# FFN input with the core's own tokens in columns 0 to 1023 and the two neighbours behind them

### What is the reference?

```python
# D_MODEL 2048, BATCH 2, SEQ 4096, DEPTH 1, D_FF 5632
def rms_norm(x, w):
    xf = x.astype(jnp.float32)
    y = xf * lax.rsqrt(jnp.mean(xf * xf, axis=-1, keepdims=True) + EPS)
    return (y * w.astype(jnp.float32)).astype(x.dtype)

def dwconv3(u, w, b):
    up = jnp.pad(u, ((0, 0), (1, 1), (0, 0)))
    return up[:, :-2] * w[0] + up[:, 1:-1] * w[1] + up[:, 2:] * w[2] + b
...
        # input projection, banded attention beside a gated width-3 convolution
        x = x + mixed @ w_out[l]
        h = rms_norm(x, ffn_norm_w[l])
        g = dwconv3(h @ w_gate[l], ffn_conv_w[l], ffn_conv_b[l])
        x = x + (jax.nn.silu(g) * (h @ w_up[l])) @ w_down[l]
    return rms_norm(x, final_norm_w)
```

### What does the change do?

The columns of `h2T` and of `r2bc` are put in another order: own tokens 0 to 1023, right neighbour 1024, left neighbour 1025. The copy into `h2T` becomes two ScalarE copies (1025 columns and 1), and so does the last step of `r2bc`, whose logarithm is now put down in another buffer. The up product reads from column 0 instead of 1. The gate product covers the same 1026 columns in the same three parts; its result is scaled into `gbuf` by two vector passes instead of one, one element for the left neighbour first and then all 1026 columns, so that `gbuf` is in the order of tokens again for the convolution. Per chunk that is one more small vector operation and one more count of the semaphore `f2`; `gbuf` is one element longer, which moves `abuf` and `r2bc` by 4 bytes.

```diff
-ABUF = GBUF + 4104
+ABUF = GBUF + 4108
...
-            e.wait_ge(s.f2, 5 * (c - 1) + 1)
+            e.wait_ge(s.f2, 6 * (c - 1) + 2)
...
         if c >= 1:
-            e.wait_ge(s.f2, 5 * c)
-        rg = _ranges(1, 1024)
+            e.wait_ge(s.f2, 6 * c)
+        rg = _ranges(0, 1024)
...
-        e.activation(out=m.h2T[:, dc, :], in_=m.xres[:, dc, :], func=AF.Copy,
-                     scale=par[:, P_W2 + dc:P_W2 + dc + 1]).then_inc(s.h2c, 1)
+        w2 = par[:, P_W2 + dc:P_W2 + dc + 1]
+        e.activation(out=m.h2T[:, dc, 0:1025], in_=m.xres[:, dc, 1:1026], func=AF.Copy, scale=w2)
+        e.activation(out=m.h2T[:, dc, 1025:1026], in_=m.xres[:, dc, 0:1], func=AF.Copy, scale=w2).then_inc(s.h2c, 1)
...
-    e.activation(out=m.r2bc, in_=m.r2bc, func=AF.Exp, scale=-0.5).then_inc(s.r2, 1)
+    e.activation(out=m.r2bc[:, 0:1025], in_=m.sqt[:, 1:1026], func=AF.Exp, scale=-0.5).then_inc(s.r2, 1)
+    e.activation(out=m.r2bc[:, 1025:1026], in_=m.sqt[:, 0:1], func=AF.Exp, scale=-0.5).then_inc(s.r2, 1)
...
     def chunk(c):
...
-        e.tensor_tensor(out=g.rearrange("p (a b) -> p a b", a=3, b=SEG), in0=m.thirds(GATE_BANK, 0, SEG),
+        left = (GATE_BANK + 2) * 512 + SEG - 1
+        e.tensor_tensor(out=g[:, 0:1], in0=ps[:, left:left + 1], in1=m.r2bc[:, 1025:1026], op=ALU.mult).then_inc(s.f2, 1)
+        e.tensor_tensor(out=g[:, 1:1027].rearrange("p (a b) -> p a b", a=3, b=SEG), in0=m.thirds(GATE_BANK, 0, SEG),
                         in1=m.r2bc.rearrange("p (a b) -> p a b", a=3, b=SEG), op=ALU.mult).then_inc(s.f2, 1)
...
-        e.tensor_tensor(out=a, in0=a, in1=m.r2bc[:, 1:1025], op=ALU.mult).then_inc(s.f2, 1)
+        e.tensor_tensor(out=a, in0=a, in1=m.r2bc[:, 0:1024], op=ALU.mult).then_inc(s.f2, 1)
```

More of the change, by code:

```diff
@@ L196, in __init__ @@
                     cv(ACT0 + 11264, [GRP, 512], BF16)]
-        self.gbuf = cv(GBUF, [NQ], F32)
+        self.gbuf = cv(GBUF, [NQ + 1], F32)
         self.abuf = cv(ABUF, [1024], F32)
@@ L641, in down @@
         ab = gi % 2
-        e.wait_ge(s.f2, 5 * GRP * (gi + 1))
+        e.wait_ge(s.f2, 6 * GRP * (gi + 1))
         for dc in range(16):
@@ L674, in last_down @@
         u = 0
-        e.wait_ge(s.f2, 5 * (NCH - 1) + 1)
+        e.wait_ge(s.f2, 6 * (NCH - 1) + 2)
         for p in range(len(PARTS)):
@@ L689, in last_down @@
                         if u == 0 and kc == GRP - 1:
-                            e.wait_ge(s.f2, 5 * NCH)
+                            e.wait_ge(s.f2, 6 * NCH)
                         ins = e.matmul(ps[:, bk * 512 + q * nt:bk * 512 + (q + 1) * nt], lhsT=m.wdb[b][:, kc, f0:f0 + 128],
@@ L831, in act_program @@
             e.wait_ge(s.mixn, 16)
-        e.activation(out=m.h2T[:, dc, :], in_=m.xres[:, dc, :], func=AF.Copy,
-                     scale=par[:, P_W2 + dc:P_W2 + dc + 1]).then_inc(s.h2c, 1)
+        w2 = par[:, P_W2 + dc:P_W2 + dc + 1]
+        e.activation(out=m.h2T[:, dc, 0:1025], in_=m.xres[:, dc, 1:1026], func=AF.Copy, scale=w2)
+        e.activation(out=m.h2T[:, dc, 1025:1026], in_=m.xres[:, dc, 0:1], func=AF.Copy, scale=w2).then_inc(s.h2c, 1)
     e.wait_ge(s.st2_mm, 1)
-    e.activation(out=m.r2bc[:, 0:2 * SEG].rearrange("p (a b) -> p a b", a=2, b=SEG),
+    e.activation(out=m.sqt[:, 0:2 * SEG].rearrange("p (a b) -> p a b", a=2, b=SEG),
                  in_=ps[:, 2 * 512:4 * 512].rearrange("p (a b) -> p a b", a=2, b=512)[:, :, 0:SEG], func=AF.Ln, scale=1.0 / D,
                  bias=m.epsT).then_inc(s.r2, 1)
-    e.activation(out=m.r2bc[:, 2 * SEG:NQ], in_=ps[:, 7 * 512:7 * 512 + SEG], func=AF.Ln, scale=1.0 / D,
+    e.activation(out=m.sqt[:, 2 * SEG:NQ], in_=ps[:, 7 * 512:7 * 512 + SEG], func=AF.Ln, scale=1.0 / D,
                  bias=m.epsT).then_inc(s.r2, 1)
     e.wait_ge(s.r2, 2)
-    e.activation(out=m.r2bc, in_=m.r2bc, func=AF.Exp, scale=-0.5).then_inc(s.r2, 1)
+    e.activation(out=m.r2bc[:, 0:1025], in_=m.sqt[:, 1:1026], func=AF.Exp, scale=-0.5).then_inc(s.r2, 1)
+    e.activation(out=m.r2bc[:, 1025:1026], in_=m.sqt[:, 0:1], func=AF.Exp, scale=-0.5).then_inc(s.r2, 1)
     for c in range(NCH):
-        e.wait_ge(s.f2, 5 * c + 1)
+        e.wait_ge(s.f2, 6 * c + 2)
         e.activation(out=m.abuf, in_=m.gbuf[:, 1:1025], func=AF.Identity, scale=par[:, P_FW1 + c:P_FW1 + c + 1],
                      bias=par[:, P_FB + c:P_FB + c + 1]).then_inc(s.f1, 1)
-        e.wait_ge(s.f2, 5 * c + 3)
+        e.wait_ge(s.f2, 6 * c + 4)
         e.activation(out=m.abuf, in_=m.abuf, func=AF.Silu).then_inc(s.f1, 1)
@@ L1039, in dve_program @@
     e.wait_ge(s.d_hf, 16)
-    e.wait_ge(s.r2, 3)
-    e.tensor_tensor(out=m.r2bc[:, 0:1026:1025], in0=m.r2bc[:, 0:1026:1025], in1=m.hf, op=ALU.mult).then_inc(s.r2m, 1)
+    e.wait_ge(s.r2, 4)
+    e.tensor_tensor(out=m.r2bc[:, 1024:1026], in0=m.r2bc[:, 1024:1026], in1=m.hf, op=ALU.mult).then_inc(s.r2m, 1)
     e.wait_ge(s.r2m, 1)
@@ L1052, in chunk @@
                                op0=ALU.mult, op1=ALU.add).then_inc(s.f2, 1)
-        e.wait_ge(s.f2, 5 * c + 2)
+        e.wait_ge(s.f2, 6 * c + 3)
         e.scalar_tensor_tensor(out=a, in0=g[:, 2:1026], scalar=par[:, P_FW2 + c:P_FW2 + c + 1], in1=a,
@@ L1056, in chunk @@
         e.wait_ge(s.f1, 2 * c + 2)
-        e.tensor_tensor(out=a, in0=a, in1=m.r2bc[:, 1:1025], op=ALU.mult).then_inc(s.f2, 1)
-        e.wait_ge(s.f2, 5 * c + 4)
+        e.tensor_tensor(out=a, in0=a, in1=m.r2bc[:, 0:1024], op=ALU.mult).then_inc(s.f2, 1)
+        e.wait_ge(s.f2, 6 * c + 5)
         e.wait_ge(s.up_mm, c + 1)
@@ L1174 @@
         hflag = np.empty((128, 2), np.float32)
-        hflag[:, 0] = valid[128]
-        hflag[:, 1] = valid[1153]
+        hflag[:, 0] = valid[1153]
+        hflag[:, 1] = valid[128]
         xeT = np.ascontiguousarray(xe.T).reshape(16, 128, EXT)
```

### What did one profiled run look like?

The page is one execution under the profiler, slowest core; times in us unless marked ns, Lnnn a source line. Parts: engine busy times, 40 slices in busy tenths (PEclk is TensorE's granted clock), DMA queues, the critical chain, the costliest instruction groups (busy, mean ns, idle before and its releaser), DMA issues.

```text
span 1430.9 us, 22012 instructions; the slowest of 8 cores (1427.5 to 1430.9 us)
## 1 busy us (share of the span) xinstructions
PE 1384.1 (97%) x8533; PEld 806.6 (56%) x8602; DVE 658.9 (46%) x1015; ACT 319.6 (22%) x586; POOL 121.5 (8%) x195
## 2 busy tenths in 40 slices
PE   4999999999999999999999999999999999999995
PEld 3566666666566655554455555445555445555475
DVE  3645666764633344443234444224443323444366
ACT  4533444452322311110001111001111001111221
POOL 1100000000010000000000000000000000100342
PEclk9999999999999999999999999999999999999997
DMA  9963333333766454443336443426444343940023
GB/s 227 219 104 55 59 60 53 52 60 61 220 153 99 76 105 78 75 74 60 70 66 103 78 78 64 75 47 115 74 75 76 68 80 61 172 82 16 0 89 148
DMA packets 34502, 126.16 MB, mean 88 GB/s; under 512 B 3936, under 2 KB 4064, under 8 KB 32352
## 3 DMA queue, kind: packets, MB, share of 16 engines
q0 software_dynamic: 23360, 97.30, 40.5%
q1 hardware_dynamic: 11040, 27.44, 5.6%
HBM read 213.63 MB, written 8.39 MB: 155 GB/s over the span
## 4 chain that ended last, share of the span: by engine, by line
PE 90%; DVE 3%; issue 2%; ACT 2%; DMA 2%; POOL 0%; SPq 0%; DVEq 0%; ACTq 0%; POOLq 0%
PE ps L616 22%; PE ps L636 21%; PE ps L656 16%; PE ps L490 14%; PE ps L552 8%; PE ps L691 3%; DMA arena<-xA 2%; DVE arena L1076 1%; PE ps L463 1%; PE ps L454 1%; PE ps L525 1%; PE ps L540 1%; PE ps L509 1%; PE ps L511 1%; PE ps L546 0%
## 5 line engine op out<-in xcount | busy, mean ns | idle before, releaser
L616 PE MATMUL ps<-arena 128*128 128x342 bf16 x2112 | 317.4, 308 | 0.0
L636 PE MATMUL ps<-arena 128*128 128x512 bf16 x1364 | 306.0, 381 | 2.4
L616 PEld LDWEIGHTS ps<-arena 128*128 128x128 bf16 x2112 | 206.0, 98 | 110.3
L490 PE MATMUL ps<-arena 128*128 128x342 bf16 (+1 forms) x1536 | 238.6, 310 | 0.9 <-ACT arena L735 0.9
L636 PEld LDWEIGHTS ps<-arena 128*128 128x128 bf16 x1408 | 138.0, 98 | 164.4 <-issue 0.2
L656 PE MATMUL ps<-arena 128*128 128x512 bf16 x1035 | 227.3, 379 | 1.1
L846 ACT ACTIVATE arena<-arena 128x1024 f32<-128x1024 f32 x44 | 54.6, 1241 | 606.7 <-DVE arena L1048 606.7
L490 PEld LDWEIGHTS ps<-arena 128*128 128x128 bf16 x1536 | 146.4, 98 | 69.6 <-issue 1.1
L656 PEld LDWEIGHTS ps<-arena 128*128 128x128 bf16 x1056 | 103.3, 98 | 124.7
L1048 DVE TENSOR_TENSOR arena<-ps,arena 128x1026 f32<-128x1026 f32 x44 | 54.0, 1227 | 207.7 <-PE ps L616 207.5
L1071 DVE TENSOR_TENSOR arena<-ps,arena 128x512 f32<-128x512 f32 x96 | 66.4, 692 | 156.5 <-PE ps L656 151.3
(11 more groups left out here) (98 smaller groups left out, 915.9 us busy)
## 6 DMA issues: line engine op xcount, KB each, us to landing
arena<-w_gate POOLq DMA_DIRECT2D x44, 512.0 KB, 5.1
arena<-w_up POOLq DMA_DIRECT2D x44, 512.0 KB, 5.1
arena<-w_down POOLq DMA_DIRECT2D x16, 1408.0 KB, 11.6
arena<-w_in POOLq DMA_DIRECT2D x32, 512.0 KB, 5.2
arena<-xT SPq DMA_DIRECT2D x16, 513.0 KB, 17.4
arena<-w_out POOLq DMA_DIRECT2D x16, 512.0 KB, 6.1
arena<-xB SPq DMA_DIRECT2D x16, 321.0 KB, 10.7
arena<-xA SPq DMA_DIRECT2D x16, 320.0 KB, 19.2
```

What stands on the lines that cost most here:

```text
L490: ins = e.matmul(ps[:, bk * 512:bk * 512 + n], lhsT=m.wob[:, (b + 4) % 8, kc, :], rhs=m.h1T[:, kc, c0:c0 + n], start=(kc == 0), stop=(kc = ...
L616: ins = e.matmul(ps[:, (GATE_BANK + k) * 512:(GATE_BANK + k) * 512 + SEG], lhsT=m.gub[:, sl, kc, :], rhs=m.h2T[:, kc, SEG * k:SEG * (k + 1 ...
L636: ins = e.matmul(ps[:, off:off + w], lhsT=m.gub[:, sl, kc, :], rhs=m.h2T[:, kc, cc:cc + w], start=(kc == 0), stop=(kc == 15))
```

### How fast was the old version?

| what | before |
|---|---|
| time, median of 3 runs | 1430.47 us (1430.3 to 1431.02) |
| profiled execution: its time / span of its slowest core (core 2) | 1431.9 us / 1430.9 us |
| span of the other seven cores | 1427.5 to 1428.6 us |
| mean granted TensorE clock, all cores | 0.990 to 0.994 |
| TensorE busy | 97% of the span |
| gate matmuls (342 columns) | 2112, busy 317.4 us |
| up matmuls (512 columns) | 1364 of 1408 in the records, busy 306.0 us |
| down matmuls (512 columns) | 1035 of 1056 in the records, busy 227.3 us |
| seven passes of a chunk, means: DVE 1227, 1288, 1285, 1226, 1225 ns; ACT 1241, 1058 ns | 8.55 us together |
| idle of TensorE before the last down product, on the last pass of chunk 43 | 0.3 us, once |

### What did the forecast say?

The prediction took TensorE to bound the FFN, so only faster matmuls could pay. Its terms summed as 1430.5 - 2.1 + 0.15 = 1428.5 us, range 1425.9 to 1430.9.

### Faster or slower?

Change in run time: -0.19%.

| | before | after |
|---|---|---|
| time, median of 16 runs | 1431.01 us | 1428.27 us |
| the same without the 3 longest of each | 1430.86 us | 1428.17 us |
| ratio after / before, 95% interval | | 0.9981 (0.9972 to 0.9989) |
| core 1 in the profiled executions: span, mean granted clock | 1427.8 us, 0.992 | 1423.9 us, 0.993 |

The change makes the kernel 0.19% faster, 2.7 us (1.6 to 4.0 us by the interval). In 3 of the 16 runs of the kernel after, the profiled one among them (cores 4 and 5 at 0.97), some cores were held at a lower clock, and the ratio leaves these out, like the 3 runs of the kernel before that took 1525 us or more. (The page's slowest core before, of the earlier trace rows, was core 2.)

The account below looks back on a forecast made before the run.

Parts of the forecast that it names:

- What bounds this stage: FFN: TensorE runs chunks without a gap, touchable wait only 0.3 us ahead of the last down product; only faster matmuls pay.
- The cause: FFN up product: starts in an odd bf16 column; in the input projection an odd start costs about 1.2 ns per matmul.
- The term's size: FFN up product: an even start saves 1.5 ns on each of 1408 matmuls, 2.1 us less.
- the lower one: FFN up product: an even up with gate's overhead of 4.4 ns instead of 5.7 gains 1.3 ns per matmul.
- the upper bound: FFN up product: an even up with down's overhead of 2.5 ns instead of 5.7 gains 3.2 ns per matmul.
- The added work: FFN chunks: 44 one-element vector operations, hidden by a chain of 8.55 us in a 14.06 us period; 0.15 us at the last.
- The strongest case against: Vector passes a fifth slower from the 4 byte shift, exposed in last chunk's chain and final norm: 1434 us; chance slower 0.05.
- The sum: Whole kernel: 1430.5 us before, less 2.1 for up, plus 0.15 for the last chunk's vector operation, gives 1428.5 us.

### Why was the prediction right?

**What bounds this stage.** The prediction said that TensorE runs the chunks without a gap, so that only a faster matmul can pay. On core 1 TensorE waited for nothing from the first up product to the last down product, and inside the latter 0.31 us once (0.42 us after), so each ns taken from the 1408 up matmuls shortens the FFN.

**The cause.** It said that up paid for its odd start column. Shown from both sides: with nothing but up's start moved from column 1 to 0, the stretch of TensorE's work from the first up product to the last down product went from 839.50 to 837.19 us and the kernel was 0.22% faster (0.12 to 0.33%); with the whole change in place but up at column 1 again, the stretch was 839.50 us and the ratio of times 1.0000 (0.9991 to 1.0010). The change itself gave 837.16 us. So the main cause of the gain is that up's operand starts in an even column: 1.66 ns less for each matmul of 512 columns, 2.34 us together.

**What the prediction's "odd" left out.** The gain is not the same in every row. An operand's rows are 2052 bytes apart, so from column 0 every fourth row starts at a multiple of 16 bytes (counted in `arena`), and from column 1 none does. Single matmuls of up in those rows went from 217.9 to 215.0 ns, in the other rows from 219.3 to 218.2 on average. Nearly half of the gain is thus from the 4 rows of 16 that came to a multiple of 16 bytes; odd against even by itself is worth 1.1 ns (0.7 to 1.8, by the row).

**How it could be seen beforehand.** In the kernel before three products had three different surcharges over columns / 2.4 GHz: down 215.8 - 213.3 = 2.5 ns, gate 146.9 - 142.5 = 4.4 ns, up 219.0 - 213.3 = 5.7 ns; and in the input projection the same product took about 1.2 ns more per matmul from an odd column than from an even one. Down's figure is what the Trainium skill, "TensorE: Matmul & The Clock Gate", section "Wait — 56ns, not 53.3ns?", states for back-to-back matmuls at the full clock: columns / 2.4 GHz + about 2.5 ns, 215.7 ns at 512 columns. By that rule, the trace agrees for down and not for gate or up: it names 2.5 ns a fixed cost per matmul, and here the surcharge depends on where the operand lies. The Trainium skill, "SBUF — State Buffer", section "Operand start alignment", allows a bf16 operand 2 bytes past a 4-byte boundary and says that its measurements timed nothing; here such a start was timed, and cost 1.66 ns more than an even one for 512 columns.

**The term's size.** The prediction took 1.5 ns x 1408 = 2.1 us, between 1.3 ns (up brought to gate's surcharge) and 3.2 ns (brought to down's). Measured: 1.66 ns and 2.34 us, a surcharge of 4.1 ns (217.4 - 213.3) instead of 5.7. That 1.5 came so near has some luck in it: it was a choice between two bounds, and gate's surcharge, from which the lower one came, is itself a mean: 144.1 ns for operands at a multiple of 16 bytes and 147.7 to 147.9 elsewhere. Why the upper bound was out of reach of this change was shown by putting the own tokens in rows of 2048 bytes, all at multiples of 16 bytes (gate without the two neighbours): up then took 215.8 ns, and the stretch another 3.49 us less, 2.4 of it up's and 1.1 gate's (0.6 for the columns left out). The changed kernel still has rows of 2052 bytes, three of four of them off such a multiple, and keeps that part of the surcharge.

**The added work.** The prediction held 44 small vector passes to be hidden, but for 0.15 us at the last chunk. Measured: the wait there went from 0.31 to 0.42 us. It is two things of about equal size: with up faster alone it was 0.36 us, with the extra pass alone 0.37. A product in front of a wait that another engine ends gives back there what it gained: here 0.05 us in the last chunk. In a chunk without a down product the vector passes end 9.3 us after they begin, in a period of 14.01 us, and TensorE never waits for them.

**The strongest case against** was that moving two buffers by 4 bytes slows the vector passes by a fifth. They took 1.22 to 1.29 us before and after.

**The sum** was -2.1 + 0.15 = -1.95 us; the trace gives -2.34 + 0.11 = -2.23 us, and the times -2.7 us (-1.6 to -4.0). The half us between trace and times lies inside the interval and isn't assigned to anything.

### What carries over to other kernels?

Where TensorE runs without a gap, compare the pace of each product (start to start, per matmul) with its columns at 2.4 GHz: a surcharge that differs between products of like shape is worth a look at where the moving operand starts in its row and how long the row is. An even start in bf16 was worth 1.66 ns of 219 here, a start at a multiple of 16 bytes in every row (rows of 2048 instead of 2052 bytes) another 1.7 ns; each is under 1% of a matmul, so it pays only in a product that is a large part of the work, and if the rearrangement stays off TensorE. Halo columns (the neighbours' tokens) are better put behind the own ones, or in a buffer of their own. Where a product mixes starts, read single matmuls: gate's mean of 146.9 ns hid that some of them took 144.1. Measure the new order as well, since in the input projection three of four places within 16 bytes took nearly the same time and only one cost about 4 ns more.

### What did the runs show that was not expected?

The spans of the eight cores spread by 2 to 8 us in every execution, before and after the change. One reason could be read from the traces. Towards the end TensorE waits about 2.1 us ahead of a column sum (L668). On some cores the granted clock falls after that wait begins. The kernel before, core 2, which set the span of its execution, and core 0, which did not (timeline of TensorE):

```profile
1395.18 2.05 PE L668 MATMUL ps<-arena 128*128 128x256 f32 x4 [2.06 <-POOL arena L432]
1397.02 10.75 PE L691 MATMUL ps<-arena 128*128 128x128 bf16 x176
1410.17 1.13 PE L668 MATMUL ps<-arena 128*128 128x128 f32 x8 [2.40 <-POOL arena L432]
```

```profile
1395.01 1.10 PE L668 MATMUL ps<-arena 128*128 128x256 f32 x4 [2.05 <-POOL arena L432]
1395.95 9.99 PE L691 MATMUL ps<-arena 128*128 128x128 bf16 x176
1406.36 1.13 PE L668 MATMUL ps<-arena 128*128 128x128 f32 x8 [0.42 <-POOL arena L432]
```

After equal waits the same four matmuls took 2.05 us on one core and 1.10 on the other; over 1392 to 1398 us the mean granted clock was 0.77 on core 2 and 1.00 on core 0, which is a part of that time spent at the lower of TensorE's two levels, 1.2 GHz. With the 176 matmuls behind them (10.75 against 9.99 us) that is 1.7 us. A later wait then was 2.40 us instead of 0.42, whether because of the clock is not shown, and core 2 ended 3.4 us behind. Core 1 lost 1.7 us before too (1.65 and 11.12 us for the same two lines) and nothing in the execution after (1.10 and 9.99), which is why its span fell by 3.9 us where the change gave 2.2. Other cores of the kernel after did lose (core 0 took 11.62 us for the 176 matmuls). The time is that of the slowest of eight cores, so this chance lies in every figure of it, and a difference of 2 us is read more surely from one stretch of one core than from the time.
